# The choice of experts in an expert layer, cut into eight steps between the dot products

## The chip, the cores and the metric

The kernel runs on one core of one Trainium2 chip. The metric is the device time of one execution in microseconds (us); lower is better. The program is a chain of two transformer blocks on 256 tokens of width 2048 in float32, all in one launch.

## The reference, cut to what matters

The first block (four mixers and a convolutional feed-forward layer) and the attention of the second block are untouched. The change lies in the last layer, `peer`, an expert layer with 16384 experts of one row each in two tables, `u` and `v`:

```python
q = (xt @ wq).reshape(T, 8, 2, 128)
s1 = jnp.einsum('thd,nd->thn', q[:, :, 0], subkeys[0])     # 128 scores per token and head, side 1
s2 = jnp.einsum('thd,nd->thn', q[:, :, 1], subkeys[1])     # the same for side 2
v1, i1 = lax.top_k(s1, 16); v2, i2 = lax.top_k(s2, 16)
cand = (v1[..., :, None] + v2[..., None, :]).reshape(T, 8, 256)
sc, ci = lax.top_k(cand, 16)
idx = i1[ci // 16] * 128 + i2[ci % 16]                      # 16 experts per token and head
gate = softmax(sc)
h = gelu(einsum('cd,chkd->chk', x, u[idx]))                 # a dot product with each chosen row of u
out = einsum('chk,chkd->cd', gate * h, v[idx])              # a weighted sum of the chosen rows of v
```

## The kernel before

**Groups.** The 256 tokens are two tiles of 128 (one token per partition), and each tile has 8 heads, so there are 16 groups `g` (0 to 15; 0 to 7 are tile 0). A group has 16 rows `r` of each table: row `r` is, for each of the 128 tokens, the `r`-th chosen expert, 128 different rows of 8 KB gathered from memory. Experts whose first key is one of 20 much-used keys are left out of the gathers and computed densely on TensorE instead (`mark_dense` pushes their index out of bounds).

**Transfers.** GpSimd issues the gathers (L673) in a fixed order: the u row of group g+1, then the v row of group g, for r = 0 to 15. They go into 8 slots in turn, so u rows use four of them and v rows the other four; a gather waits until the row that lay in its slot four values of r earlier has been used. Before the rows of a group GpSimd also waits on `experts`, the choice of the group after the next. SyncE brings the rows of the dense keys in the same stretch.

**VectorE.** It does one dot product per u row (`dot_row`, L2872), adds every fourth v row itself (`add_row`, L2882) and makes the choices. Its order is written out by hand, in the loop over `g` and `r` near the end: for each `r` the dot product of group g+1, then a v row where it is VectorE's, then a piece of a choice, then a scaling of a dense product (L2900).

**Choices.** `CHOICES` says which choices are made during which group: (2, 8), (3, 9), (4, 10), (5, 11), (6, 12), (7, 13) during groups 0 to 5, one each, 14 and 15, during groups 6 and 7, none later. Choices 0 and 1 are made ahead of the loop. A choice has two parts. `choose_sides` finds the 16 largest of the 128 scores of each side with their places, and marks the dense keys. `choose_sums` forms the 256 sums, finds the 16 largest, looks up the two keys of each (`experts_of`, a comparison with an iota, a product and a sum over 16 x 16 for each side), writes `expert` for GpSimd (semaphore `experts`) and the shifted scores for the softmax (semaphore `best_shift`). Each instruction waits for the one before (`link`). The first choice of a group has its sides ahead of r = 0 and its sums behind r = 5, the second its sides behind r = 8 and its sums behind r = 12.

**End of a group.** After r = 15 VectorE does `dots_done` (L2877), which lets ScalarE take the gelu of the 16 dot products (L1121). VectorE then scales the gates of the choices made in that group (`take_gates`, L2890 and L2891; each waits for `best_exp` of that choice), and `weigh` (L2896) multiplies gates and gelu once the gelu is there.

**ScalarE.** In one group its order is: gelu (L1121), 12 diagonal matrices from the row weights (L1126), in groups 0 and 1 four copies of query and score products for two heads, `best_exp` of each choice of the group (L1056, the exponential, which waits for `best_shift`), then the gelu of the dense products (L1137). Exponential and gelu use different tables, so that a table load stands between them.

**TensorE.** It adds 12 of the 16 v rows of a group, each as 8 matmuls with a diagonal matrix (L2012), and between them does other work: queries and scores in groups 0 and 1, the dense score products (L1970) in groups 2 to 6.

Of the kernel before, what the change touches and what calls it, by code (L numbers as in the profile page):

```python
# [6 lines left out]
ALU = mybir.AluOpType  # L7
# [4 lines left out]
X_AXIS = mybir.AxisListType.X  # L12
# [164 lines left out]
def build(nc, a, out, scratch, shifted):  # L177
# [10 lines left out]
    def at(name, n):  # L188

        return sem(name), n + STEP_OF[name][1] if name in STEP_OF else n  # L190
# [3 lines left out]
    tb = lambda name, w=None: tab[:, TAB_AT[name][0]:TAB_AT[name][0] + (w or TAB_AT[name][1])]  # L194
# [103 lines left out]
    def s_blocks(lo, hi):  # L298
# [76 lines left out]
    FEW = TOP // 2  # L375
# [1661 lines left out]
    def _(vec):  # L2037
# [745 lines left out]
        out2_tile(1, 1, 4)  # L2783
        out2_tile(1, 3, 3, "x_done")

        def top16(n, scores, values, places, rest=False):

            for half in range(2):
                r = slice(8 * half, 8 * half + 8)
                for c in range(n if half or not rest else 0):  # L2790
                    ins = vec.max(out=values(c)[:, r], in_=scores(c))
                if half or not rest:
                    link(ins)
                    for c in range(n):
                        ins = vec.max_index(out=places(c)[:, r], in_max=values(c)[:, r], in_values=scores(c))
                    link(ins)
                if half == 0:
                    for c in range(n):
                        ins = vec.match_replace(out=scores(c), in_to_replace=values(c)[:, r], in_values=scores(c), imm_value=-3.0e38)
                    link(ins)  # L2800

        def choose_sides(g, rest=False):
# [3 lines left out]
            val = peer["val"]  # L2806
            if not rest:
                vec.wait_ge(*at("later_out" if t else "score_out", h + 1))
            top16(2, lambda c: scores[:, c, :], lambda c: val[:, c, :], lambda c: at_u[:, c, :], rest)
            link(vec.tensor_copy(peer["at_f"], at_u))  # L2810
# [10 lines left out]
        def experts_of(g, n, lo, shift):  # L2821
# [4 lines left out]
            for s, (op, arg, f, e) in enumerate(((ALU.logical_shift_right, shift, "hi_f", "e1"), (ALU.bitwise_and, n - 1, "lo_f", "e2"))):  # L2826
                link(vec.tensor_scalar(part, pick, arg, None, op))
                link(vec.tensor_copy(peer[f][:, 0, 0:n], part))
                link(vec.tensor_tensor(hot, peer[f][:, 0, 0:n].unsqueeze(2).to_broadcast(wide), tb("iota")[:, 0:n].unsqueeze(1).to_broadcast(wide), ALU.is_equal))
                link(vec.tensor_tensor(hot, hot, peer["at_f"][:, s, 0:n].unsqueeze(1).to_broadcast(wide), ALU.mult))  # L2830
                link(vec.tensor_reduce(peer[e][:, 0, 0:n], hot, X_AXIS, ALU.add))
            e1, own = peer["e1"][:, 0, 0:n], slice(TOP * g + lo, TOP * g + n)
            vec.tensor_copy(peer["pick1"][:, 0, own], e1[:, lo:n])
            link(vec.tensor_copy(peer["pick2"][:, 0, own], peer["e2"][:, 0, lo:n]))
            link(vec.scalar_tensor_tensor(out=e1, in0=e1, scalar=float(P), in1=peer["e2"][:, 0, 0:n], op0=ALU.mult, op1=ALU.add))
            link(vec.tensor_copy(expert[:, 0, TOP * g + lo:TOP * g + n], e1[:, lo:n]), "experts")  # L2836

        def choose_few():

            vec.wait_ge(*at("score_out", 1))  # L2840
            val, best, few = peer["val"], peer["best"][:, 0, 0:FEW], slice(0, FEW)
            for c in range(2):
                ins = vec.max(out=val[:, c, few], in_=peer["score"][:, 0, c])
# [10 lines left out]
            experts_of(0, FEW, 0, 3)  # L2854

        def choose_sums(g, lo=0):
# [5 lines left out]
            top16(1, lambda c: sums, lambda c: best, lambda c: pick_u[:, 0, :])  # L2862
            experts_of(g, TOP, lo, 4)
# [113 lines left out]
        for g in range(GS):  # L2977
            for c in CHOICES[g - 1] if 0 < g <= len(CHOICES) else (0, 1) if g == 0 else ():
                take_gates(c)
            weigh(g)  # L2980
            if g < len(CHOICES):
                choose_sides(CHOICES[g][0])
            if g == HEADS:
                join(0)
            if g == 1:
                vec.wait_ge(*at("rstd_row", 1))
                link(vec.tensor_copy(rstd_rows, ps[:, 7, 0:T]))
            for r in range(TOP):
# [69 lines left out]
```

## Time and profile before

| what | value |
|---|---|
| median of 3 runs | 3155.86 us (3148.78 to 3162.56) |
| profiled execution: time, span | 3153.12 us, 3151.4 us |
| busy in the span: PE, DVE, POOL, ACT | 93%, 66%, 32%, 17% |
| gathers and GpSimd's other transfers (queue q0) | 509.27 MB |
| groups 0 to 5 (two choices each) | 1957.51 to 2433.19 us |
| groups 6 and 7 (one choice each) | 2433.19 to 2579.92 us |
| groups 8 to 15 up to the last gelu (no choice) | 2579.92 to 3097.20 us |

The group limits are the starts of the 16 gelu instructions of L1121 on ScalarE. PE is TensorE, DVE VectorE, ACT ScalarE, POOL GpSimd. PEclk is the granted TensorE clock as a share of full speed, and the DMA share is the mean busy share of the 16 DMA engines. A share of busy time is read stage by stage here: in the expert layer several engines are busy for most of each group, and what counts is which wait ends last.

### The profile page before, as it was taken

The numbers are of one execution on the slowest core, as the hardware profiler recorded it, in microseconds if no ns is written. First come the engines' busy times: TensorE is split into PE (matmuls) and PEld (weight loads), VectorE is DVE, ScalarE is ACT, GpSimd is POOL, SyncE is SP. The second block draws the span as 40 slices with busy tenths as digits, with TensorE's granted clock in tenths as the row PEclk, the third lists the DMA queues.
The fourth block names the chain that finished last, engine by engine and source line by source line (L and its number), as shares of the span: only waits on it lengthen the run. The fifth ranks groups of instructions, "written<-read, shape, count | busy, mean of one in ns | idle before, by whom it ended". The sixth has DMA issues, their size and how long they took to land.

```text
span 3151.4 us, 30727 instructions
## 1 busy us (share of the span) xinstructions
PE 2918.5 (93%) x10523; PEld 1809.1 (57%) x10523; DVE 2078.9 (66%) x3273; ACT 541.6 (17%) x1360; POOL 993.0 (32%) x713
## 2 busy tenths in 40 slices
PE   5999998989999999999999997999999979988897
PEld 2444566578888885444558656555555535543333
DVE  5655467288766665454107759888888787876675
ACT  1000134121111100001007411111111126610001
POOL 2111200000000000000004205666665788885674
PEclk9999989999999999999999998999999989999999
DMA  9999641457554554554550258999999999999997
GB/s 388 346 396 397 235 134 41 172 188 254 186 173 162 170 166 170 175 175 148 159 202 26 95 187 295 377 375 376 361 371 377 370 365 372 374 393 401 381 383 302
DMA packets 256027, 836.80 MB, mean 266 GB/s; under 512 B 33041, under 2 KB 60889, under 8 KB 200153
## 3 DMA queue, kind: packets, MB, share of 16 engines
q0 software_dynamic: 99840, 509.27, 41.3%
q1 hardware_dynamic: 155653, 325.38, 29.7%
q8 instruction: 65, 1.06, 0.1%
q10 hardware_dynamic: 416, 0.66, 0.1%
q14 instruction: 53, 0.43, 0.0%
HBM read 960.35 MB, written 8.44 MB: 307 GB/s over the span
## 4 chain that ended last, share of the span: by engine, by line
PE 63%; DMA 12%; DVE 10%; issue 8%; POOL 4%; ACT 2%; POOLq 0%; DVEq 0%; SPq 0%; ACTq 0%
PE ps L1577 17%; PE ps L1205 12%; PE ps L1623 8%; PE ps L2012 8%; DMA arena<-in_peer_v,proj 7%; PE ps L1247 4%; PE ps L1821 3%; DVE tab L2872 2%; DMA arena<-in_peer_u,proj 2%; PE ps L1997 2%; POOL proj L673 2%; DMA proj<-in_peer_u,proj 2%; POOL arena L673 2%; PE ps L1331 2%; PE ps L1947 1%
## 5 line engine op out<-in xcount | busy, mean ns | idle before, releaser
L2012 PE MATMUL ps<-arena,gates 128*128 128x512 f32 x548 | 298.5, 696 | 121.2 <-DMA arena<-in_peer_v,proj 82.7
L2012 PE MATMUL ps<-proj,gates 128*128 128x512 f32 x864 | 394.0, 599 | 14.5 <-DMA proj<-in_peer_v,proj 14.5
L1205 PE MATMUL ps<-ring,hT 128*128 128x512 f32 (+3 forms) x960 | 372.0, 550 | 1.8 <-DVE arena L2555 1.8
L2872 DVE CUSTOM_DVE_ANT_0 tab<-arena,yT 128x2048 bf16<-128x2048 f32 x128 | 292.4, 2292 | 104.2 <-DMA arena<-in_peer_u,proj 94.5
L2872 DVE CUSTOM_DVE_ANT_0 tab<-proj,yT 128x2048 bf16<-128x2048 f32 x128 | 291.3, 2292 | 87.7 <-DMA proj<-in_peer_u,proj 73.1
L1205 PEld LDWEIGHTS ps<-ring,hT 128*128 128x128 f32 x960 | 179.4, 191 | 191.1 <-issue 164.2
L2012 PEld LDWEIGHTS ps<-arena,gates 128*128 128x128 f32 x548 | 118.0, 223 | 286.4 <-issue 233.1
L673 POOL DMA_INDIRECT arena<-in_peer_u,proj x128 | 205.6, 1606 | 219.8 <-DVE proj L2836 121.2
L2012 PEld LDWEIGHTS ps<-proj,gates 128*128 128x128 f32 x864 | 162.1, 192 | 192.5 <-issue 189.7
L673 POOL DMA_INDIRECT proj<-in_peer_v,proj x128 | 228.6, 1786 | 115.4 <-PE ps L2012 84.5
L643 POOL COPY proj<-proj 128x256 f32 (+1 forms) x16 | 5.9, 394 | 813.4 <-DVE proj L2609 813.4
L1577 PE MATMUL ps<-arena,yT 128*128 128x256 f32 x1056 | 242.3, 379 | 0.0
L673 POOL DMA_INDIRECT arena<-in_peer_v,proj x128 | 208.9, 1632 | 100.1 <-PE ps L2012 58.3
L673 POOL DMA_INDIRECT proj<-in_peer_u,proj x128 | 212.6, 1661 | 63.1 <-issue 37.3
L1577 PEld LDWEIGHTS ps<-arena,yT 128*128 128x128 f32 x1056 | 199.0, 190 | 26.2
L2097 DVE SCALAR_TENSOR_TENSOR arena<-arena,c_col 128x1024 f32<-128x1024 f32 (+1 forms) x120 | 154.2, 1285 | 62.4 <-DMA arena<-in_w_mod 59.4
L1577 PE MATMUL ps<-ring,hT 128*128 128x256 f32 x704 | 166.4, 379 | 1.2 <-ACT hT L713 1.2
L2443 DVE TENSOR_TENSOR arena<-ring 128x512 f32<-128x512 f32 x88 | 61.0, 693 | 148.3 <-PE ps L1577 147.9
L2882 DVE SCALAR_TENSOR_TENSOR x<-arena,proj,x 128x2048 f32<-128x2048 f32 x59 | 138.6, 2350 | 12.6 <-DMA arena<-in_peer_v,proj 12.2
L590 POOL DMA_DIRECT2D arena<-in_w_mod x80 | 57.5, 720 | 280.6 <-PE ps L1205 118.3
L1577 PEld LDWEIGHTS ps<-ring,hT 128*128 128x128 f32 x704 | 133.7, 190 | 20.0 <-ACT hT L713 1.4
L1970 PE MATMUL ps<-hT,ring 128*128 128x256 f32 x640 | 144.7, 379 | 0.0
(550 smaller groups left out, 4406.8 us busy)
## 6 DMA issues: line engine op xcount, KB each, us to landing
arena<-in_w_mod POOLq DMA_DIRECT2D x80, 1024.0 KB, 9.8
ring<-in_ffn_w_gate SPq DMA_DIRECT2D x44, 1024.0 KB, 5.0
ring<-in_ffn_w_up SPq DMA_DIRECT2D x44, 1024.0 KB, 5.0
ring<-in_ffn_w_down SPq DMA_DIRECT2D x88, 512.0 KB, 5.0
ring<-in_w_in SPq DMA_DIRECT2D x40, 1024.0 KB, 10.1
ring<-in_peer_uT SPq DMA_DIRECT2D x20, 1024.0 KB, 8.7
ring<-in_peer_v SPq DMA_DIRECT2D x20, 1024.0 KB, 8.9
ring<-in_w_out SPq DMA_DIRECT2D x16, 1024.0 KB, 5.2
```

Of the source, the lines that this page charges most:

```text
L673: pool_eng.indirect_dma_start(row_slots[n % ROWS], None, table, bass.IndirectOffsetOnAxis(expert[:, 0, TOP * g + r:TOP * g + r + 1], 0), b ...
L1205: ins = pe.matmul(ps[:, 2 * (b % 2) + t, 0:w], lhs[:, KS * (order[s] if between and b == 0 else s) + k, P * t:P * (t + 1)], ring[:, s, k, ...
L1247: ins = pe.matmul(ps[:, 2 * b + t, 0:FIRST], hT[:, KS * q + k, P * t:P * (t + 1)], ring[:, b, k, 0:FIRST], start=(q == 0 and k == 0), stop ...
L1331: ins = pe.matmul(ps[:, bank + t, :], yT[:, KS * OUT1[u][1] + k, P * t:P * (t + 1)], ring[:, u % SLOTS, k, :], start=(start and k == 0), s ...
L1577: ins = pe.matmul(up_ps(m, UP_PLACE[name], 1), tokens(j), weights[:, j, :], start=first and name in UP_FIRST, stop=(q == SLOTS - 1 and j = ...
L1623: return pe.matmul(ps[:, bank[name], :], lhs, rhs, start=(k == 0), stop=(k == HALF_K - 1))
L1821: return pe.matmul(ps[:, bank[name], :], lhs, rhs, start=(k == 0), stop=(k == OUT2_HALF - 1))
L1970: ins = pe.matmul(dense_ps(i), dense_ring(i)[:, P * k:P * (k + 1)], hT[:, k, :], start=(k == 0), stop=(k == KT - 1))
L2012: ins = pe.matmul(ps[:, 4 * t + b, :], diag[:, j, :], row_slots[n % ROWS][:, NB * b:NB * (b + 1)], start=(h == 0 and j == 0), stop=(h == H ...
L2097: ins = vec.scalar_tensor_tensor(out=to, in0=w, scalar=c, in1=to, op0=ALU.mult, op1=ALU.add)
L2872: vec.tensor_tensor_reduce(junk[r % 2], slot, xs[:, g // HEADS], 1.0, 0.0, ALU.mult, ALU.add, peer["h16"][:, 0, r:r + 1]).then_inc(sem(f"f ...
L2882: link(vec.scalar_tensor_tensor(out=x[:, t], in0=row_slots[n % ROWS], scalar=peer["row_weight"][:, 0, TOP * g + r:TOP * g + r + 1], in1=x[ ...
```

## The change

Each choice is cut into eight steps, and a step stands behind each dot product: in group g the first choice takes its steps behind r = 0 to 7, the second behind r = 8 to 15. In groups 6 and 7 the one choice takes r = 0 to 7. The instructions of a choice and their order within it stay the same; the helpers are taken apart so that they can be called step by step. The choices 0 and 1 ahead of the loop keep their places. The steps:

0. `first_sides`: the 8 largest scores of both sides, and their places
1. `other_sides`: take these out, the next 8 largest
2. `all_sides`: the places of these, and a conversion to float
3. `mark_dense`
4. `first_sums`: the 256 sums, the 8 largest, and their places
5. `other_sums`: take these out, the next 8 and their places
6. `keys_of(0)`: the key of side 1
7. `keys_of(1)`, `experts_of` (sets `experts`), `shifted_best` (sets `best_shift`)

```diff
+        def choose_step(g, step):
+
+            if step == 0:
+                first_sides(g)
+            if step == 1:
+                other_sides(g)
+            if step == 2:
+                all_sides(g)
+            if step == 3:
+                mark_dense(TOP)
+            if step == 4:
+                first_sums(g)
+            if step == 5:
+                other_sums(g)
+            if step == 6:
+                keys_of(0, TOP, 4)
+            if step == 7:
+                keys_of(1, TOP, 4)
+                experts_of(g, TOP, 0)
+                shifted_best(g)
...
             weigh(g)
-            if g < len(CHOICES):
-                choose_sides(CHOICES[g][0])
             if g == HEADS:
                 join(0)
...
                 elif r not in by_pe(g):
                     add_row(g, r)
-                if g < len(CHOICES):
-                    if r == 5:
-                        choose_sums(CHOICES[g][0])
-                    if r in (8, 12) and len(CHOICES[g]) > 1:
-                        (choose_sides if r == 8 else choose_sums)(CHOICES[g][1])
+                if g < len(CHOICES) and r < FEW * len(CHOICES[g]):
+                    choose_step(CHOICES[g][r // FEW], r % FEW)
```

`FEW` is 8. The rest of the diff moves the bodies of `top16`, `choose_sides`, `choose_sums` and `experts_of` into these smaller functions without a change in what they issue.

## Rows read from the trace of the kernel before

**Rows 1.** Busy time by stretch: groups 0-5, 6-7, 8-15; columns in the first line
```profile
core 0: us, PE busy (x) PEld busy (x) DVE busy (x) ACT busy (x) POOL busy (x), PEclk, DMA share, GB/s
1957.51:2433.19 475.68, 437.03 (x1378) 263.66 (x1378) 418.80 (x796) 53.16 (x141) 299.30 (x191) 0.96 0.95 369
2433.19:2579.92 146.73, 121.66 (x320) 63.27 (x320) 117.63 (x175) 15.57 (x39) 110.90 (x65) 0.93 0.95 369
2579.92:3097.20 517.28, 463.60 (x1392) 231.51 (x1393) 382.75 (x394) 135.49 (x371) 389.29 (x224) 0.95 0.98 385
```

**Rows 2.** Waits of VectorE in groups 0 to 5: us in total, times, longest
```profile
DVE tab L2872 <- DMA arena<-in_peer_u,proj: 20.4, 10, 5.4
DVE tab L2872 <- DMA proj<-in_peer_u,proj: 16.2, 8, 3.5
```

**Rows 3.** Waits of GpSimd in groups 0 to 5
```profile
POOL proj L673 <- PE ps L2012: 57.0, 25, 5.1
POOL arena L673 <- PE ps L2012: 34.4, 14, 6.2
POOL arena L673 <- DVE proj L2872: 30.7, 8, 7.0
...
POOL proj L673 <- DVE proj L2872: 8.2, 2, 6.1
```

**Rows 4.** Timeline of VectorE: choice 5 in group 3, start and duration first
```profile
2195.55 0.49 DVE L2791 MAX8 arena<-arena 128x8 f32<-128x128 f32 x2
...
2200.06 2.29 DVE L2872 CUSTOM_DVE_ANT_0 tab<-arena,yT 128x2048 bf16<-128x2048 f32 x1
...
2221.92 0.42 DVE L2861 TENSOR_TENSOR arena<-arena 128x256 f32<-128x256 f32 x1
...
2226.67 0.42 DVE L2827 TENSOR_SCALAR proj<-proj 128x16 uint32<-128x16 uint32 x1
...
2229.62 0.42 DVE L2900 TENSOR_TENSOR ring<-ps,vrows 128x256 f32<-128x256 f32 x1
```

**Rows 5.** Timeline of GpSimd: three gathers of group 3
```profile
2226.12 1.00 POOL L673 DMA_INDIRECT proj<-in_peer_v,proj  x1 [1.96 <-PE ps L2012]
2233.17 2.29 POOL L673 DMA_INDIRECT proj<-in_peer_u,proj  x1 [6.05 <-DVE proj L2872]
2235.76 1.97 POOL L673 DMA_INDIRECT proj<-in_peer_v,proj  x1 [0.30 <-issue]
```

**Rows 6.** Busy time by stretch, two pieces of group 3 (columns as in rows 1)
```profile
2233.00:2236.00 3.00, 2.88 (x7) 1.44 (x8) 3.00 (x3) 0.00 (x0) 2.52 (x2) 1.00 0.77 325
2269.00:2272.00 3.00, 3.00 (x15) 2.64 (x15) 3.00 (x3) 0.00 (x0) 2.66 (x2) 1.00 0.05 19
```

**Rows 7.** Timeline of TensorE in group 3
```profile
2246.96 3.60 PE L2012 MATMUL ps<-proj,gates 128*128 128x512 f32 x8
2255.38 6.73 PE L2012 MATMUL ps<-arena,gates 128*128 128x512 f32 x8 [4.82 <-DMA arena<-in_peer_v,proj]
2261.94 3.62 PE L1970 MATMUL ps<-hT,ring 128*128 128x256 f32 x16
```

**Rows 8.** Timeline of ScalarE: the end of group 3
```profile
2263.37 0.31 ACT L1056 ACTIVATE proj<-proj,stat 128x16 f32<-128x16 f32 x1 [33.34 <-DVE proj L2864]
...
2263.79 1.28 ACT L1137 ACT_TABLE_LOAD   x1
2265.08 1.37 ACT L1137 ACTIVATE ring<-ring 128x256 f32<-128x256 f32 x4
2273.17 0.22 ACT L1121 ACTIVATE proj<-proj 128x16 f32<-128x16 f32 x1 [6.72 <-DVE proj L2877]
```

**Rows 9.** Timeline of VectorE: from group 2 to group 3
```profile
2191.65 2.35 DVE L2882 SCALAR_TENSOR_TENSOR x<-arena,proj,x 128x2048 f32<-128x2048 f32 x1
2194.14 0.17 DVE L2877 SCALAR_TENSOR_TENSOR proj<-proj 128x16 f32<-128x16 f32 x1
...
2195.34 0.18 DVE L2896 TENSOR_TENSOR proj<-proj 128x16 f32<-128x16 f32 x1
```

More of the change, by code:

```diff
@@ L2784, in _ @@
         out2_tile(1, 3, 3, "x_done")
[L2786 to L2800, printed above, removed]
@@ L2802, in choose_sides, with largest, places_of @@
-        def choose_sides(g, rest=False):
+        def largest(scores, values, half):
+            for score, value in zip(scores, values):
+                ins = vec.max(out=value[:, 8 * half:8 * half + 8], in_=score)
+            link(ins)
+        def places_of(scores, values, places, half):
+            r = slice(8 * half, 8 * half + 8)
+            for score, value, place in zip(scores, values, places):
+                ins = vec.max_index(out=place[:, r], in_max=value[:, r], in_values=score)
+            link(ins)
@@ L2804, in choose_sides, with without_largest, sides_of @@
+        def without_largest(scores, values):
+            for score, value in zip(scores, values):
+                ins = vec.match_replace(out=score, in_to_replace=value[:, 0:8], in_values=score, imm_value=-3.0e38)
+            link(ins)
+        def sides_of(g):
             t, h = g // HEADS, g % HEADS
             scores = peer["score"][:, h] if t == 0 else later[:, 2 * h:2 * h + 2, :]
-            val = peer["val"]
+            return [scores[:, c, :] for c in range(2)], [peer["val"][:, c, :] for c in range(2)], [at_u[:, c, :] for c in range(2)]
@@ new lines, in first_sides, with other_sides, all_sides @@
+        def first_sides(g):
+            scores, values, places = sides_of(g)
+            vec.wait_ge(*at("later_out" if g >= HEADS else "score_out", g % HEADS + 1))
+            largest(scores, values, 0)
+            places_of(scores, values, places, 0)
+        def other_sides(g):
+            scores, values, _ = sides_of(g)
+            without_largest(scores, values)
+            largest(scores, values, 1)
+        def all_sides(g):
+            places_of(*sides_of(g), 1)
+            link(vec.tensor_copy(peer["at_f"], at_u))
@@ L2807, in choose_sides @@
+        def choose_sides(g, rest=False):
             if not rest:
-                vec.wait_ge(*at("later_out" if t else "score_out", h + 1))
-            top16(2, lambda c: scores[:, c, :], lambda c: val[:, c, :], lambda c: at_u[:, c, :], rest)
-            link(vec.tensor_copy(peer["at_f"], at_u))
+                first_sides(g)
+            other_sides(g)
+            all_sides(g)
             mark_dense(TOP)
@@ L2819, in mark_dense, with keys_of @@
             link(vec.scalar_tensor_tensor(out=first, in0=marked, scalar=float(CODE), in1=first, op0=ALU.mult, op1=ALU.add))
-        def experts_of(g, n, lo, shift):
+        def keys_of(side, n, shift):
+            op, arg, f, e = ((ALU.logical_shift_right, shift, "hi_f", "e1"), (ALU.bitwise_and, n - 1, "lo_f", "e2"))[side]
             wide = [P, n, n]
@@ L2825, in experts_of @@
             pick, part = pick_u[:, 0, 0:n], part_u[:, 0, 0:n]
[L2826 to L2831, printed above, removed]
+            link(vec.tensor_scalar(part, pick, arg, None, op))
+            link(vec.tensor_copy(peer[f][:, 0, 0:n], part))
+            link(vec.tensor_tensor(hot, peer[f][:, 0, 0:n].unsqueeze(2).to_broadcast(wide), tb("iota")[:, 0:n].unsqueeze(1).to_broadcast(wide), ALU.is_equal))
+            link(vec.tensor_tensor(hot, hot, peer["at_f"][:, side, 0:n].unsqueeze(1).to_broadcast(wide), ALU.mult))
+            link(vec.tensor_reduce(peer[e][:, 0, 0:n], hot, X_AXIS, ALU.add))
+        def experts_of(g, n, lo):
             e1, own = peer["e1"][:, 0, 0:n], slice(TOP * g + lo, TOP * g + n)
@@ L2853, in choose_few, with first_sums @@
             link(vec.max_index(out=pick_u[:, 0, few], in_max=best, in_values=sums))
-            experts_of(0, FEW, 0, 3)
-        def choose_sums(g, lo=0):
+            for side in range(2):
+                keys_of(side, FEW, 3)
+            experts_of(0, FEW, 0)
+        def first_sums(g):
             val, best = peer["val"], peer["best"][:, g, :]
@@ L2861, in choose_sums, with other_sums, shifted_best @@
             link(vec.tensor_tensor(sums.rearrange("p (i j) -> p i j", i=TOP), val[:, 0, :].unsqueeze(2).to_broadcast(wide), val[:, 1, :].unsqueeze(1).to_broadcast(wide), ALU.add))
-            top16(1, lambda c: sums, lambda c: best, lambda c: pick_u[:, 0, :])
-            experts_of(g, TOP, lo, 4)
-            link(vec.tensor_tensor(peer["weight"][:, 0, TOP * g:TOP * (g + 1)], best, best[:, 0:1].to_broadcast([P, TOP]), ALU.subtract), "best_shift")
+            largest([sums], [best], 0)
+            places_of([sums], [best], [pick_u[:, 0, :]], 0)
+        def other_sums(g):
+            sums, best = peer["sum"][:, 0, :], peer["best"][:, g, :]
+            without_largest([sums], [best])
+            largest([sums], [best], 1)
+            places_of([sums], [best], [pick_u[:, 0, :]], 1)
+        def shifted_best(g):
+            best = peer["best"][:, g, :]
+            link(vec.tensor_tensor(peer["weight"][:, 0, TOP * g:TOP * (g + 1)], best, best[:, 0:1].to_broadcast([P, TOP]), ALU.subtract), "best_shift")
+        def choose_sums(g, lo=0):
+            first_sums(g)
+            other_sums(g)
+            for side in range(2):
+                keys_of(side, TOP, 4)
+            experts_of(g, TOP, lo)
+            shifted_best(g)
+        def choose_step(g, step):
+            if step == 0:
+                first_sides(g)
+            if step == 1:
+                other_sides(g)
+            if step == 2:
+                all_sides(g)
+            if step == 3:
+                mark_dense(TOP)
+            if step == 4:
+                first_sums(g)
+            if step == 5:
+                other_sums(g)
+            if step == 6:
[3 more added lines that the diff above has]
+                experts_of(g, TOP, 0)
+                shifted_best(g)
         def dot_row(g, r):
```

## The prediction

> **What bounds the kernel now.** Only groups 0 to 7 of the expert layer can change, so I first read the busy time by stretch for three pieces of that layer [rows 1]. In groups 0 to 5, where two choices are made per group, a group takes 475.68 / 6 = 79.3 us. Three resources are nearly full at once: the DMA engines are busy for 0.95 of it, VectorE for 418.80 / 475.68 = 88%, and TensorE for 92%. In groups 8 to 15, where no choice is made, the DMA share is 0.98 and the rate 385 GB/s against 369 GB/s. So the layer is close to the limit of its transfers in both stretches, and what is missing in the early one is 0.03 of the DMA time.
>
> Then I looked for who lets the DMA engines go idle. The view of waits shows that VectorE waits in groups 0 to 5 for u rows only, 20.4 + 16.2 = 36.6 us in 18 waits [rows 2]. GpSimd, which issues the gathers, waits 57.0 + 34.4 us for TensorE to free a v slot and 30.7 + 8.2 = 38.9 us for VectorE to free a u slot, the latter in only 10 waits [rows 3]. Few and long waits point to something in lumps. The timeline shows the lump: the sums of choice 5 hold VectorE from 2221.92 to 2229.62, 7.70 us in which no dot product frees a slot [rows 4]. GpSimd has its last gather before it at 2226.12 and the next one only at 2233.17, after 6.05 us of waiting for the dot product [rows 5]. The DMA share right behind is 0.77, and at the end of the same group, after TensorE in its turn waited 4.82 us for a late v row and then ran the row in 6.73 us instead of 3.60 us, it is 0.05 for 3 us [rows 6, 7]. The late transfers come back as waits of the consumers. That is a loop of lumps between three engines, none of which is short of time on average by itself.
>
> **The change, part by part.**
>
> *What is removed and added.* No instruction is removed or added. A choice costs VectorE 2200.06 - 2195.55 = 4.51 us for the sides and 7.70 us for the sums [rows 4], 12.2 us together, and there are 14 such choices in the loop, before and after. There is a cost of zero for the cuts: every instruction of a choice waits for the one before by itself already, so a dot product between two of them adds no wait. VectorE's time without its waits for u rows in groups 0 to 5 is 475.7 - 36.6 = 439 us, 73.2 us per group.
>
> *What is moved: smoothing.* The four steps of the sides are 4.51 / 4 = 1.1 us each on average, steps 4 to 6 are (2226.67 - 2221.92) / 3 = 1.6 us each, and step 7 is 2229.62 - 2226.67 = 2.95 us [rows 4]. The longest pause between two dot products that comes from choosing falls from 7.70 us to 2.95 us, and the block of 4.51 us at the start of a group, ahead of the first dot product, goes. A value of r then costs VectorE about 73.2 / 16 = 4.6 us, evenly, against 79.3 / 16 = 5.0 us now. What is late next is the transfers themselves. I size the gain by them: the DMA engines work 0.95 x 475.68 = 451.9 us in groups 0 to 5; at the share of 0.98 that groups 8 to 15 reach [rows 1] this takes 461.1 us, a gain of 14.6 us. From below the gain is bounded by nothing (the pauses cost nothing if the transfers are late for another cause), from above by VectorE's 439 us. I take 14.6 us because groups 8 to 15 are the same loop with the same slots and no lumps. In groups 6 and 7 the single choice makes one block of each kind; the same step gives 146.73 x (1 - 0.95 / 0.98) = 4.5 us, of which I take 2 us, because VectorE is busy for only 80% there and its lumps matter less.
>
> *What is moved: the end of a group.* This is the part that costs. Step 7 of the second choice stands behind r = 15, the last thing ahead of `dots_done`; before, it stood behind r = 12. ScalarE's queue is in order: `best_exp` of that choice waits for `best_shift`, and behind it stand the table load, the dense gelus, and then the gelu (L1121) of the next group, for which VectorE waits at `weigh` and TensorE through the diagonals. Before, that queue was empty when `dots_done` came: ScalarE had been idle for 6.72 us [rows 8], and from `dots_done` to `weigh` VectorE took 2195.34 - 2194.14 = 1.20 us [rows 9]. After, the queue starts when step 7 ends. From the exponential to the end of four dense gelus it is 2265.08 + 1.37 - 2263.37 = 3.08 us, plus 0.22 us for the gelu and about 0.1 us of hand-over, 3.4 us [rows 8]; so `weigh` comes 2.2 us later in groups 3 to 5. In group 2 there are three dense gelus, a third of a microsecond less: 1.9 us. In groups 0 and 1 there are none: 0.42 + 1.28 + 0.22 + 0.1 = 2.0 us, so 0.8 us each. The sum is 3 x 2.2 + 1.9 + 2 x 0.8 = 10.1 us. In groups 6 and 7 the exponential comes behind r = 7 and nothing is late.
>
> Is that on the path? VectorE's time becomes 439 + 10.1 = 449 us, still below the 461.1 us of the transfers, so on average it hides behind them: the eight slots hold rows that are on their way meanwhile. The margin is thin in groups 2 to 5, (461.1 - 449) / 6 = 2 us per group, and TensorE starts its rows later too and may run its first one at the lower level, 6.73 us for 3.60 us, as it did after a wait of 4.82 us [rows 7]. So I charge 1 us for each of these four groups, 4 us; the bounds are 0 and 10.1 us. TensorE itself has room: 12 rows of 3.60 us and 8 half products of 3.62 us [rows 7] are 72 us in a group of groups 2 to 5, at most, as these overlap at their ends.
>
> *Other queues.* No DMA is issued from the moved code. GpSimd waits on `experts` for the choice of the group after the next when it starts a group; it runs at most four values of r ahead of the dot products, at about r = 12, and the first choice of a group now ends behind r = 7 (before, r = 5), the second is needed six groups later. The scores that a choice needs are written two groups earlier or more. Neither wait ends last.
>
> *A rule against the change.* In the trace a gather's instruction takes 1.00 us while VectorE makes a choice and 2.29 us while it does a dot product [rows 5]. The Trainium skill, page "SBUF — State Buffer", section "SBUF: two separate sides", says that VectorE and GpSimd share one port pair as an exclusive lock, and that a transfer issued by GpSimd waits for its descriptors while VectorE holds it. By that rule the clear stretches of 4.5 and 7.7 us, in which GpSimd can issue several gathers, would be worth keeping, and the sum would be that of rival B below. The two durations agree with the rule as a price; whether it decides is worked out there from rows alone.
>
> **The sum.** -14.6 - 2 + 4 = -12.6 us against the profiled execution: 3153.1 - 12.6 = 3140.5 us. The median of the runs lies 2.7 us above the profiled execution, so I forecast 3143 us.
>
> **The rivals.**
>
> *A, the lumps were not the cause, and the end of a group is paid.* For it: GpSimd's larger wait is for TensorE, 91.4 us against 38.9 us [rows 3], and TensorE's rows come in their own uneven pattern, with a pause every fourth row, that the change does not touch. Against it: TensorE's waits follow late v rows, which GpSimd issues in order behind the blocked u rows. Then nothing is gained and 0 to 10.1 us are lost: 3156 to 3166 us. Chance 0.18.
>
> *B, slower: the gathers lose their clear stretches.* With a step of 1.1 us between two dot products a gather of 1.00 us hardly fits, so that nearly each one runs into a dot product or an addition and takes 2.3 us, with 0.3 us between two [rows 5]. 32 gathers are then 32 x 2.6 = 83.2 us, 3.9 us more than a group takes now, and GpSimd becomes the bound: +23 us over six groups, 3179 us. It decides once the mean gather exceeds 79.3 / 32 - 0.3 = 2.18 us; now it is 299.30 / 191 = 1.57 us [rows 1]. Against it: steps 4 to 7 leave room, VectorE's waits leave room, and in groups 8 to 15 a mean of 389.29 / 224 = 1.74 us was enough for 0.98 of the DMA time [rows 1]. Chance 0.14.
>
> *C, the transfers come fully even.* The eight groups move 369 GB/s for 622.4 us; at the 385 GB/s of groups 8 to 15 [rows 1] they need 596.5 us, 25.9 us less: 3130 us. For it: smooth slots keep the DMA queue deep. Against it: VectorE with the longer end of a group would have to run without any wait in groups 2 to 5. Chance 0.18.
>
> **How the numbers follow.** The forecast has the remaining 0.50, with a range of its own from 3134 to 3152 us. About 0.5%, 15.8 us, is what a measurement of this kernel can tell from no change, so "faster" begins below 3140 us, "slower" above 3172 us. Faster: C whole and a third of the forecast's case, 0.18 + 0.17 = 0.35. Slower: B, 0.14. The same: 0.51. The range for 8 in 10 goes from 3124 us, C less the scatter of the runs (6 us), to 3168 us, the end of A; it leaves out B and a little at the lower end.
>
> **What would show it.** Right: GpSimd's waits for dot products in groups 0 to 5 fall from 38.9 us to under 15 us, with none above 3 us; the DMA share rises from 0.95 to 0.97 or more; VectorE's busy time stays; `weigh` follows `dots_done` by about 3.4 us in groups 3 to 5 and 1.2 us from group 6 on, the exponential of the second choice standing right ahead of the dense gelus. Wrong: a mean gather above 2.1 us (B), or a DMA share that stays at 0.95 with GpSimd still waiting over 90 us for TensorE (A).

## The result: slower by 0.4%, lost at the ends of the groups

The changed kernel takes 3169.43 us (median of 8 runs, 3163.58 to 3177.48) against 3156.6 us before (8 runs, 3148.21 to 3163.39). The ratio is 1.0043, with a 95% interval from 1.0028 to 1.0058. So it is slower by about 13 us, just above the upper end of the range I gave (3168 us). The difference is smaller than the 0.5% that the prediction named as the least one to tell from no change, but the interval excludes no change, and the sign is the other one from the forecast. (A ratio is estimated together with its interval and is not exactly the quotient of the two medians.)

The busy time by stretch of the changed kernel, with the columns of [rows 1], again for groups 0 to 5, 6 and 7, and the rest (here a group is counted from the first diagonal matrix on ScalarE to that of the next group), and then groups 0 to 5 of the kernel before, counted in the same way:

```profile
1959.39:2448.51 489.12, 436.76 (x1378) 264.08 (x1378) 416.73 (x797) 52.70 (x142) 320.31 (x193) 0.95 0.93 362
...
2448.51:2592.29 143.78, 121.43 (x320) 62.98 (x320) 116.40 (x173) 15.56 (x39) 103.01 (x61) 0.93 0.95 365
...
2592.29:3109.80 517.51, 464.39 (x1393) 231.89 (x1394) 382.29 (x391) 135.29 (x370) 388.61 (x223) 0.95 0.98 384
```

```profile
1958.88:2434.46 475.58, 437.03 (x1378) 263.66 (x1378) 418.70 (x797) 53.16 (x142) 299.20 (x191) 0.96 0.95 369
```

Groups 0 to 5 took 475.58 us before, so they are 13.5 us longer; groups 6 and 7 are 2.4 us shorter (146.19 us before) and the rest is within 1 us of before (516.55 us). These are one profiled execution of each kernel, 3163.58 us and 3153.12 us. VectorE's busy time in groups 0 to 5 hardly moved (416.73 us against 418.70 us). The DMA share fell from 0.95 to 0.93, where I had forecast 0.97 or more. The time that is lost is time in which the DMA engines did less.

Who waited? The view of waits of the changed kernel in groups 0 to 5, TensorE, VectorE and GpSimd (us in total, times, longest), the lines that answer to [rows 2, 3]:

```profile
PE ps L2012 <- ACT gates L1126: 51.7, 6, 18.5
PE ps L2012 <- DMA arena<-in_peer_v,proj: 11.1, 7, 4.2
PE ps L2012 <- DMA proj<-in_peer_v,proj: 2.3, 3, 1.0
...
DVE tab L2942 <- DMA proj<-in_peer_u,proj: 37.4, 25, 4.6
DVE proj L2966 <- ACT proj L1121: 10.0, 6, 2.1
...
POOL proj L673 <- PE ps L2012: 67.0, 29, 4.6
POOL arena L673 <- DVE proj L2942: 28.5, 7, 6.4
...
POOL arena L673 <- PE ps L2012: 17.2, 7, 4.0
POOL proj L673 <- DVE proj L2942: 1.9, 1, 1.9
```

and of TensorE in the kernel before, in its groups 0 to 5:

```profile
PE ps L2012 <- DMA arena<-in_peer_v,proj: 27.0, 10, 5.6
PE ps L2012 <- ACT gates L1126: 25.8, 5, 18.5
PE ps L2012 <- DMA proj<-in_peer_v,proj: 0.6, 2, 0.3
```

One wait has doubled: TensorE waits 51.7 us in place of 25.8 us for the diagonal matrices (L1126), the first thing that the row weights of a group release. 18.5 us of both is the first group, which is the same in every kernel here. Part of it is an exchange, since TensorE's waits for v rows fall from 27.6 us to 13.4 us; both kinds together rise from 53.4 us to 65.1 us, by 11.7 us, which is near the 13.5 us that the stretch is longer. VectorE's wait at `weigh` (L2966, ScalarE's gelu) is new, 10.0 us in 6 times. VectorE's waits for u rows are more and shorter, 25 in place of 18, but not less in total (37.4 us against 36.6 us in [rows 2]).

This is the end of group 3 in the changed kernel, VectorE and then ScalarE:

```profile
2278.09 2.35 DVE L2952 SCALAR_TENSOR_TENSOR x<-arena,proj,x 128x2048 f32<-128x2048 f32 x1
2280.59 0.17 DVE L2851 TENSOR_SCALAR proj<-proj 128x16 uint32<-128x16 uint32 x1
...
2283.41 0.18 DVE L2947 SCALAR_TENSOR_TENSOR proj<-proj 128x16 f32<-128x16 f32 x1
...
2286.66 0.17 DVE L2966 TENSOR_TENSOR proj<-proj 128x16 f32<-128x16 f32 x1 [2.09 <-ACT proj L1121]
```

```profile
2283.41 0.31 ACT L1056 ACTIVATE proj<-proj,stat 128x16 f32<-128x16 f32 x1 [36.71 <-DVE proj L2904]
...
2283.83 1.28 ACT L1137 ACT_TABLE_LOAD   x1
2285.12 1.33 ACT L1137 ACTIVATE ring<-ring 128x256 f32<-128x256 f32 x4
2286.36 0.20 ACT L1121 ACTIVATE proj<-proj 128x16 f32<-128x16 f32 x1
```

Behind the last v row (2278.09) comes the last step of the second choice, 2.82 us, and behind that ScalarE's queue: exponential, table load, four dense gelus, the gelu. `weigh` starts 3.25 us after `dots_done` (L2947), against 1.20 us in [rows 9], so 2.05 us later. The step and this delay together are 4.9 us.

And this is what TensorE makes of it: its first row in groups 1 to 6 (the wait before it in brackets), in the changed kernel and then before:

```profile
2044.03 6.51 PE L2012 MATMUL ps<-arena,gates 128*128 128x512 f32 x8 [9.18 <-ACT gates L1126]
2126.97 6.01 PE L2012 MATMUL ps<-arena,gates 128*128 128x512 f32 x8 [8.66 <-ACT gates L1126]
2209.16 3.70 PE L2012 MATMUL ps<-arena,gates 128*128 128x512 f32 x8 [1.59 <-ACT gates L1126]
2287.33 6.04 PE L2012 MATMUL ps<-arena,gates 128*128 128x512 f32 x8 [6.46 <-ACT gates L1126]
2367.66 5.14 PE L2012 MATMUL ps<-arena,gates 128*128 128x512 f32 x8 [7.28 <-ACT gates L1126]
2448.96 5.45 PE L2012 MATMUL ps<-arena,gates 128*128 128x512 f32 x8 [5.58 <-ACT gates L1126]
```

```profile
2038.67 5.86 PE L2012 MATMUL ps<-arena,gates 128*128 128x512 f32 x8 [5.65 <-DMA arena<-in_peer_v,proj]
2116.32 6.30 PE L2012 MATMUL ps<-arena,gates 128*128 128x512 f32 x8 [4.61 <-ACT gates L1126]
2196.00 3.70 PE L2012 MATMUL ps<-arena,gates 128*128 128x512 f32 x8 [1.60 <-ACT gates L1126]
2276.43 3.70 PE L2012 MATMUL ps<-arena,gates 128*128 128x512 f32 x8 [0.55 <-ACT gates L1126]
2355.65 3.70 PE L2012 MATMUL ps<-arena,gates 128*128 128x512 f32 x8 [0.55 <-ACT gates L1126]
2434.91 5.40 PE L2012 MATMUL ps<-arena,gates 128*128 128x512 f32 x8 [3.62 <-ACT gates L1126]
```

Before, TensorE waited for 1.6 us or less at three of the six ends, and for 3.6 to 5.7 us at the other three (in group 1 for a v row). Now it has finished its rows and is idle for 5.6 to 9.2 us at five of six ends. After such a wait the first row takes 5.14 to 6.51 us in place of 3.70 us, at a granted clock of 0.56 to 0.72 over the row, where it is 1.00 in group 3; so a part of each runs at the lower of the clock's two levels (0.50 from 2044 to 2049 us, in group 1). The same is seen before in groups 1, 2 and 6.

The slots come free that much later as well. VectorE's own first dot product stands behind `weigh`, and TensorE's first row behind the diagonals. GpSimd, whose queue is in order, waits for both, here at the start of group 1 in the changed kernel:

```profile
2047.12 1.00 POOL L673 DMA_INDIRECT arena<-in_peer_u,proj  x1 [6.44 <-DVE proj L2942]
2051.34 2.63 POOL L673 DMA_INDIRECT arena<-in_peer_v,proj  x1 [3.22 <-PE ps L2012]
```

At the starts of groups 1, 2, 4, 5 and 6 it waits 3.8 to 6.4 us for the dot product and then 2.3 to 3.2 us for the next slot, and the transfers of the group start with a hole. The busy time by stretch (columns as in [rows 1]) shows it for the first 30 us of groups 1 and 2, in the kernel before and then in the changed one:

```profile
2036.94:2066.94 30.00, 28.27 (x89) 17.82 (x90) 25.04 (x48) 3.61 (x12) 17.66 (x12) 0.90 0.98 378
2115.87:2145.87 30.00, 29.55 (x87) 17.56 (x88) 26.40 (x55) 4.90 (x13) 20.18 (x14) 0.90 0.92 342
```

```profile
2043.58:2073.58 30.00, 29.55 (x92) 18.64 (x93) 26.92 (x50) 3.62 (x12) 15.31 (x11) 0.90 0.83 309
2126.52:2156.52 30.00, 29.55 (x88) 17.59 (x89) 26.92 (x50) 4.90 (x13) 16.24 (x11) 0.91 0.81 291
```

In groups 4 and 5 the DMA share of the first 30 us is 0.81 and 0.81, against 0.98 and 0.97 before. Group 3, the one whose first row TensorE waited for only 1.59 us, starts at 0.96, against 0.98 before.

### The profile page after: what moved, and what is told of

The parts are those of the page before. It is cut to its first block, busy times and chain, and to the rows that moved or that the text cites. A ratio compares the mean times of both kernels' runs of the same rounds, so it can differ in the third digit from the quotient of the medians.

```text
span 3161.5 us, 30738 instructions
## 1 busy us (share of the span) xinstructions
PE 2913.6 (92%) x10523; PEld 1806.5 (57%) x10523; DVE 2076.2 (66%) x3273; ACT 541.1 (17%) x1360; POOL 1008.4 (32%) x713
## 4 chain that ended last, share of the span: by engine, by line
PE 66%; DMA 12%; DVE 9%; issue 6%; POOL 4%; ACT 2%; POOLq 0%; DVEq 0%; ACTq 0%
PE ps L1577 17%; PE ps L1205 12%; PE ps L2012 10%; PE ps L1623 8%; DMA arena<-in_peer_v,proj 6%; DMA proj<-in_peer_u,proj 4%; PE ps L1247 4%; PE ps L1821 3%; DVE tab L2942 2%; PE ps L1970 2%; PE ps L1997 2%; POOL proj L673 2%; POOL arena L673 2%; PE ps L1331 2%; PE ps L1344 1%
## 5 line engine op out<-in xcount | busy, mean ns | idle before, releaser
L673 POOL DMA_INDIRECT arena<-in_peer_v,proj x128 | 223.9, 1749 | 110.2 <-PE ps L2012 67.5
```

The source lines that it names most:

```text
L673: pool_eng.indirect_dma_start(row_slots[n % ROWS], None, table, bass.IndirectOffsetOnAxis(expert[:, 0, TOP * g + r:TOP * g + r + 1], 0), b ...
```

## Experiments

Two theories stood after this reading. **T:** the end of a group is the loss: VectorE's late step and ScalarE's queue behind it reach TensorE. **G** (rival B of the prediction): the gathers lose the clear stretches in which VectorE does no wide operation. The ratios below are to runs of the kernel before that were taken beside each experiment (medians of 3153.95 to 3156.6 us), with 95% intervals. "Waits for the diagonals" are TensorE's, in groups 0 to 5, with the 18.5 us of the first group in all of them; the last column adds its waits for v rows there. Both come from one profiled execution each.

| kernel | us | ratio | waits for the diagonals, us | with waits for v rows, us |
|---|---|---|---|---|
| before (first comparison) | 3156.6 | 1 | 25.8 | 53.4 |
| changed | 3169.43 | 1.0043 (1.0028 to 1.0058) | 51.7 | 65.1 |
| e1, last step behind r = 14 | 3157.42 | 1.0009 (0.9998 to 1.0021) | 40.3 | 57.0 |
| e2, exponential a group later | 3159.9 | 1.0016 (1.0004 to 1.0029) | 42.2 | 58.1 |
| e3, blocks of before, last step late | 3170.99 | 1.0059 (1.0045 to 1.0074) | 50.3 | 61.3 |
| e4, six places | 3147.28 | 0.9972 (0.9960 to 0.9984) | 26.3 | 50.9 |
| e5, six places, early gelu | 3147.08 | 0.9977 (0.9965 to 0.9989) | 27.9 | 50.8 |
| e6, before, early gelu | 3159.39 | 1.0015 (1.0002 to 1.0028) | 36.6 | 53.4 |
| e7, six places, one earlier | 3147.39 | 0.9977 (0.9968 to 0.9987) | 29.4 | 51.1 |
| e8, six places, late shift | 3148.1 | 0.9981 (0.9968 to 0.9994) | 38.4 | 50.2 |
| e9, six places, late last step alone | 3152.87 | 0.9999 (0.9989 to 1.0010) | 44.8 | 54.4 |
| e10, six places, two later | 3150.24 | 0.9984 (0.9975 to 0.9994) | 26.8 | 53.4 |

### The last step one place earlier, and the queue by itself (e1, e2)

e1 changes one place of sixteen. In the cuts of code here `...` stands for lines left out, and `TOP` is 16. A new function `steps_at` gives the steps behind each dot product:

```diff
+            pairs = [(FEW * n + step, c, step) for n, c in enumerate(CHOICES[g]) for step in range(FEW)]
+            return [(c, step) for place, c, step in pairs if min(place, TOP - 2) == r]
...
-                if g < len(CHOICES) and r < FEW * len(CHOICES[g]):
-                    choose_step(CHOICES[g][r // FEW], r % FEW)
+                for c, step in steps_at(g, r):
+                    choose_step(c, step)
```

> The changed kernel with one thing altered: the last step of the second choice stands behind r = 14 (together with the step before it) in place of r = 15, so that dots_done follows the last v row directly and ScalarE can do the exponential, the table load and the dense gelus during r = 15. Theory T (the end of a group: TensorE has nothing to do until the new row weights are there, and starts slowly): TensorE's waits for the diagonals in groups 0 to 5 fall from 51.7 us to about 26 us as before the change, and the time falls from 3169 us by 10 us or more, to 3145 to 3158 us. Theory G (the gathers lose their clear stretches to the dot products that now alternate with short steps): 15 of 16 places stay as they are, so 3166 to 3170 us, with TensorE's waits for the diagonals shorter but waits for v rows longer by as much.

e2 leaves VectorE's places alone and moves ScalarE's work (on VectorE `take_gates` of the second choice moves a group later with it):

```diff
-            if g < len(CHOICES):
-                for c in CHOICES[g]:
-                    best_exp(c)
+            for c in (CHOICES[g - 1][1:] if 0 < g <= len(CHOICES) else ()) + (CHOICES[g][:1] if g < len(CHOICES) else ()):
+                best_exp(c)
...
-            for c in CHOICES[g - 1] if 0 < g <= len(CHOICES) else (0, 1) if g == 0 else ():
+            for c in ((0, 1) if g == 0 else (CHOICES[g - 2][1:] if 1 < g <= len(CHOICES) + 1 else ()) + (CHOICES[g - 1][:1] if g <= len(CHOICES) else ())):
                 take_gates(c)
```

> The changed kernel, in which ScalarE's exponential of the second choice of a group (and VectorE's scaling of its gates) is done one group later, so that at the end of a group the gelu no longer stands behind an exponential, a table load and up to four dense gelus. The last step of the choice stays behind r = 15. Theory T, with ScalarE's queue as its part: weigh follows dots_done by 1.2 us again in place of about 2.3 to 3.2 us; the time falls by some 10 us of the 12.8 us lost if the queue is the whole, by 3 to 6 us (3163 to 3166 us) if the 2.95 us of the last step on VectorE is the larger part. Theory G: no change, 3167 to 3171 us.

e1 gives back most of the loss: 1.0009. e2 gives back 1.0043 - 1.0016 = 0.27%, some 9 us, where I had expected 3 to 6 us or 10 us (the two intervals just touch); VectorE's wait at `weigh` is gone from its list. Both speak for T: neither touches the other fifteen places, to which G puts the loss. In both the waits for the diagonals stay near 40 us, so T's "about 26 us" for e1 was a miss: VectorE reaches the end of a group after TensorE even with nothing behind r = 15. In e1 two steps, 6 and 7, now stand together behind r = 14.

### The late step alone, in the kernel before (e3)

```diff
+            first, second = CHOICES[g][0], CHOICES[g][1:]
+            found = [(first, step) for step in range(4, 8)] if r == 5 else []
+            for c in second:
+                found += [(c, step) for step in {8: range(0, 4), 12: range(4, 7), 15: (7,)}.get(r, ())]
+            return found
...
+            if g < len(CHOICES):
+                for step in range(4):
+                    choose_step(CHOICES[g][0], step)
```

These lines stand in the changed kernel and put its blocks back where they were before; only the last step of the second choice stays behind r = 15, and with it comes ScalarE's queue.

> The kernel before with its blocks, and one thing of the change alone: the last step of the second choice (the second key, the expert numbers, the shift of the scores; 2.95 us) is moved from behind r = 12 to behind r = 15. Theory T: TensorE's waits for the diagonals grow by 3 to 5 us at each of five or six ends of a group, and the time rises from 3156 us by 8 to 20 us, to 3164 to 3176 us, without any smoothing. Theory G: the gathers keep their clear stretches, so no change, 3154 to 3159 us.

This is the decisive run. The clear stretches are there (4.5 us for the sides, 7.7 us for the sums of the first choice, some 4.8 us for the rest of the second), nothing is smoothed, and moving 2.95 us of work three places on costs 0.59% (0.45% to 0.74%), as much as the whole change or more. Its waits, of VectorE at `weigh` and of TensorE for the diagonals, are those of the changed kernel:

```profile
DVE proj L2966 <- ACT proj L1121: 10.0, 6, 2.1
...
PE ps L2012 <- ACT gates L1126: 50.3, 6, 18.5
```

The mean gather in groups 0 to 5 is 302.27 / 193 = 1.57 us, what it was before the change. So G is not needed for a loss of this size.

### The steps without the end: six places (e4)

```diff
+            places = (0, 0, 1, 1, 2, 3, 4, 5)
+            return [(c, step) for n, c in enumerate(CHOICES[g]) for step in range(FEW) if 7 * n + places[step] == r]
```

> The changed kernel with each choice in six places in place of eight: steps 0 and 1 together, 2 and 3 together, then 4, 5, 6 and 7 by themselves; the first choice behind r = 0 to 5, the second behind r = 7 to 12, nothing behind r = 6 and r = 13 to 15. The longest pause of the dot products stays 2.95 us, and the choice is done as early as in the kernel before. Theory T with a gain from smoothing as forecast: the end of a group costs what it did before, and 3140 to 3150 us. Theory T without a gain from smoothing: as before the change, 3153 to 3160 us. Theory G: still slower than before, 3162 to 3170 us.

With steps 0 and 1, and 2 and 3, taken together, the second choice ends behind r = 12, as it did before the change. This kernel beats both the kernel before and the changed one: 0.9972, about 9 us less than before. So smoothing does bring something; the time is in the slower part of what T with a gain expected. The busy time of groups 0 to 5, and of the first 30 us of groups 1 and 2, in e4:

```profile
1961.26:2429.46 468.20, 435.14 (x1378) 263.34 (x1378) 421.08 (x797) 53.15 (x142) 308.26 (x190) 0.96 0.96 376
```

```profile
2039.66:2069.66 30.00, 28.73 (x92) 18.20 (x93) 28.01 (x59) 3.61 (x12) 17.27 (x12) 0.91 0.96 377
2118.41:2148.41 30.00, 29.36 (x87) 17.58 (x88) 28.82 (x59) 5.29 (x15) 21.28 (x14) 0.91 0.96 370
```

The hole at the start of these groups is gone (0.96 against 0.83 and 0.81 in the changed kernel), and groups 0 to 5 take 468.20 us against 475.58 us before and 489.12 us after.

### Can the end be shortened further? (e5, e6, e7)

e5 and e6 call `dots_done` ahead of VectorE's last v row, in e4 and in the kernel before; e7 moves the second choice of e4 one place ahead (`6 * n` for `7 * n`).

```diff
                 if g + 1 < GS:
                     dot_row(g + 1, r)
+                    if r == TOP - 1:
+                        dots_done(g + 1)
...
-            if g + 1 < GS:
-                dots_done(g + 1)
```

> The kernel with each choice in six places, and dots_done called right behind the dot product of r = 15, ahead of VectorE's own v row of r = 15, so that ScalarE takes the gelu during that addition of 2.35 us. Theory T (what stands between the last dot product and the row weights is paid by TensorE): weigh comes up to 1 us earlier after the addition (the hand-over to ScalarE and back, about 0.5 us, is hidden; the addition itself still stands ahead of weigh), so 3 to 8 us less than the 3147 us of six places alone over 15 ends of a group: 3139 to 3145 us. Rival (the ends of groups are now covered by late v rows, and TensorE waits for the diagonals only where VectorE is late anyway): 3145 to 3150 us, no difference.

> The kernel before, with nothing of the change, and dots_done called right behind the dot product of r = 15, ahead of VectorE's own v row. Theory T: the end of a group gets some tenths of a microsecond shorter for TensorE, 0 to 8 us less than before, 3148 to 3156 us. Rival (the end of a group in the kernel before is covered): 3153 to 3158 us.

> Six places per choice, the second choice one place earlier than in the run with six places (behind r = 6 to 11 in place of 7 to 12). If what counts is that VectorE has its extra work behind it early in the group, so that its last dot products run ahead of TensorE's last rows: 0 to 5 us less than 3147 us, TensorE's waits for the diagonals at or below 26 us. If evenness counts more (a pause more without a step at the end, a step more in a row at the start): 3147 to 3153 us, with VectorE's waits for u rows larger at the end of a group.

None gains. e5 and e7 cannot be told from e4. For e5 that is what its rival said: what is left of the end of a group is covered there. e7 fits its second expectation, at its fast edge: no gain, waits for the diagonals of 29.4 us, and VectorE's waits for u rows at 26.5 us in place of 19.4 us in e4. e6 misses both of its expectations slightly on the slow side, with waits for the diagonals of 36.6 us in place of 25.8 us, made up by shorter waits for v rows (53.4 us in all, as before). In its profile the loss does not lie in groups 0 to 5, which take 474.00 us (475.58 us before), but from group 8 on, 578.5 us to the end against 570.8 us; why stays open.

### The parts of the end in the six places (e8, e9)

e8 moves one instruction of 0.17 us, the shift of the scores, to behind r = 15, so that only ScalarE's queue is late. e9 moves the whole last step and empties the queue as in e2, so that only VectorE is late. First e8:

```diff
                 experts_of(g, TOP, 0)
+            if step == 8:
                 shifted_best(g)
...
+            return found + [(c, 8) for n, c in enumerate(CHOICES[g]) if (5, TOP - 1)[n] == r]
```

and e9, beside the lines of e2:

```diff
+            return [(c, step) for n, c in enumerate(CHOICES[g]) for step in range(FEW) if (TOP - 1 if n and step == 7 else 7 * n + places[step]) == r]
```

> Six places per choice, and one instruction of the second choice moved from behind r = 12 to behind r = 15: the shift of the scores (0.18 us on VectorE), on which ScalarE's exponential waits. So VectorE's work stays where it is, and ScalarE's queue at the end of a group is that of the changed kernel: exponential, table load, dense gelus, then the gelu that weigh waits for. Theory T with the queue as a cause of its own: VectorE waits some 10 us at weigh in six ends of a group, TensorE's waits for the diagonals rise from 26 us to 35 us or more, and the time rises from 3147 us to 3152 to 3160 us. If the queue alone is hidden by rows that TensorE still has: 3146 to 3150 us.

> Six places per choice, and the whole last step of the second choice (2.95 us on VectorE) moved from behind r = 12 to behind r = 15, with ScalarE's exponential of that choice done one group later, so that its queue is empty at the end of a group. This is the price of VectorE's step alone. Theory T: the last dot products come 2.95 us earlier and weigh at the same time as in six places, so little or nothing: 3146 to 3152 us, TensorE's waits for the diagonals within 4 us of 26 us. If the step behind the last dot product costs by its place: 3152 to 3160 us.

In e8 VectorE waits 10.1 us at `weigh` and TensorE 38.4 us for the diagonals, as expected, but the time hardly moves: 0.9981 against 0.9972, intervals that overlap. In e9 TensorE waits 44.8 us and the ratio is 0.9999, some 8 us more than e4, where theory T had little or nothing; 3152.87 us is at the edge of the other expectation, a step that costs by its place. So with six places the late step is the larger part, and the queue costs when it comes on top of a late step: 9 us in the changed kernel (e2), about nothing behind an early VectorE (e8). As far as kernels of six and eight places can be compared, the two don't add up as a sum of two prices. The wait for the diagonals is no price by itself either: e1, e2 and e8 have nearly the same (38 to 42 us) and lie at 1.0009, 1.0016 and 0.9981. The last column of the table shows why. In e8 TensorE waits 12.1 us more for the diagonals than in e4 and 12.8 us less for v rows, so that nothing is lost; in e1 and e2 the two kinds together are 6 to 7 us more than in e4. TensorE's busy time in groups 0 to 5 is 432 to 439 us in every kernel, so it is the sum of its waits that goes with the length of the stretch. That sum names no cause, but it shows whether a wait was new or only changed its name.

### Eight places or the lateness? (e10)

Against e4:

```diff
-            return [(c, step) for n, c in enumerate(CHOICES[g]) for step in range(FEW) if 7 * n + places[step] == r]
+            return [(c, step) for n, c in enumerate(CHOICES[g]) for step in range(FEW) if 9 * n + places[step] == r]
```

> Six places per choice as in the run with six places, but the second choice two places later, behind r = 9 to 14, so that it ends where the run with the last step behind r = 14 ends (3157 us), which has eight places per choice. If the 10 us between those two runs come from the lateness of VectorE's work in the group: 3153 to 3159 us, TensorE's waits for the diagonals near 40 us. If they come from the number of places (eight short steps against six longer ones, with the gathers that run into dot products): 3145 to 3150 us, those waits near 26 us and a shorter mean gather than with eight places.

The waits stay at 26.8 us and the ratio is 0.9984 (0.9975 to 0.9994), which cannot be told from e4 and lies below e1 (0.9998 to 1.0021). So ending the choice two places later costs little, 0.12% of the 0.37% between e4 and e1 by the middle values, and most of the 0.37% comes from something else. The second expectation put that to the number of places; its waits came true, and the time, 3150.24 us, lies at the edge of its 3145 to 3150 us. The run doesn't isolate the number, though: e1 has two steps behind r = 14, 1.6 + 2.95 = 4.5 us, where e10 has one of 2.95 us, so VectorE is also later in e1. The mean gather, 302.69 / 190 = 1.59 us here and 317.87 / 192 = 1.66 us in e1, doesn't settle it either: with six places it is 308.26 / 190 = 1.62 us in e4 and 317.73 / 193 = 1.65 us in e9. VectorE's waits for u rows are 26.8 us against 33.9 us in e1. So why e1 does worse than e10 stays open between the number of places, with G as a smaller effect, and the longer end.

## Why the prediction was wrong, point by point

**The view of the stretch was right, the size of the gain was not.** The lumps do cost: taken out without a late end, they give about 9 us (e4). The DMA share of groups 0 to 5 rises from 0.95 to 0.96 there, not to the 0.98 that I borrowed from groups 8 to 15. By the profiles, the term of 14.6 us for groups 0 to 5 is 475.58 - 468.20 = 7.4 us in e4, half of it; the 2 us for groups 6 and 7 is 2.4 us in the changed kernel. Groups 8 to 15 are also not quite the same loop without lumps, as I had called them: from group 11 on TensorE adds 9 of the 16 v rows and VectorE 7.

**The cost of the cuts, zero, agrees with the traces.** VectorE's busy time in the stretch is 416.73 us after and 418.70 us before, and its dot products wait less for its own earlier instructions than before (1.1 us against 3.6 + 1.4 = 5.0 us).

**The lateness was sized right and charged wrong.** I worked out 10.1 us of waiting at `weigh` and the trace shows 10.0 us in 6 waits; for group 3, 3.4 us from `dots_done` to `weigh`, and it is 3.25 us. The step that failed is "so on average it hides behind them", with the charge of 4 us. I compared VectorE's new total of 449 us with the 461.1 us of the transfers. But an average says nothing on the ends of the groups, where TensorE can add no v row of the new group and VectorE starts no further dot product before `weigh`. The chain that ends there holds the last dot product, the v row, the 2.95 us of step 7, which I never counted as part of it, and the queue. I costed step 7 as VectorE's time, which did not change, and not as a delay of the others. TensorE's waits for the diagonals rise by 51.7 - 25.8 = 25.9 us, of which 11.7 us are left when its shorter waits for v rows are taken off. The transfers do not cover that: their slots come free behind `weigh`, GpSimd waits there for 3.8 to 6.4 us at five of six ends, and the DMA share at the start of a group falls to 0.81. In place of 4 us the late step costs 0.59%, some 19 us, in the kernel before (e3), and its last place alone 1.0043 - 1.0009 = 0.34%, some 11 us, in the changed one (e1). Against e4, the changed kernel pays 1.0043 - 0.9972 = 0.71%, some 22 us, for where its steps stand; the part of it between e4 and e1 has no shown cause.

**The lower clock was named, and its price is not shown.** Five of the six first rows take 5.14 to 6.51 us in place of 3.70 us, where before three of them took 5.40 to 6.30 us. That comes to 32.85 us for the six against 28.66 us. But TensorE's busy time over groups 0 to 5 is the same (436.76 us against 437.03 us), as slow rows behind waits for v rows inside groups 1 to 5 became fewer, two in place of four. No run isolates it.

**Rival A** came nearest in time (3156 to 3166 us), with half of its reason: the end is paid, but the lumps were a cause as well. Its sign did not come as written: the DMA share fell to 0.93, and GpSimd waits 67.0 + 17.2 = 84.2 us for TensorE, not over 90 us.

**Rival B** asked for a mean gather above 2.18 us; it is 320.31 / 193 = 1.66 us. The two durations of a gather in [rows 5] are 1.00 us and 2.29 us. The Trainium skill (page "SBUF — State Buffer", section "SBUF: two separate sides") says that VectorE and GpSimd share a port pair as an exclusive lock. The two durations agree with that as a price, but no run here shows that the lock is the reason. The mean gather does rise by 0.09 us, but e3, with its clear stretches and 1.57 us, has the highest time of all. So longer gathers do not decide here.

**Rival C** did not come: no kernel reached 3130 us.

**Of the signs that I named,** GpSimd's waits for dot products fell only from 38.9 us to 28.5 + 1.9 = 30.4 us, not below 15 us; I had read them as lumps alone, and the longest left (6.4 us) is the one behind `weigh` at the start of group 1. The DMA share fell in place of rising. The signs on VectorE's busy time and on the order and timing at `weigh` came as said, but for 0.73 us in place of 1.2 us from group 6 on; they show only that the change did what it was built to do.

## What to carry to other kernels

Spreading work evenly helps only up to the point where another engine takes its start from the end of the sequence: what stands between the last result and that start can be paid by that engine, and by everything that waits for a slot behind it, even if the spread engine's own total is unchanged (e3), unless the engine that waits still has other work (e8). Before a step is moved late, follow its semaphore into the in-order queue of the engine that it wakes, and count what stands behind it there (here a table load and four activations ahead of the one that was wanted). An average that leaves room does not by itself hide a wait at a fixed point of each round; cost such a point for each engine that has to pass it. And when a wait grows, look whether another wait of the same engine shrank: only the sum is lost time.

## What the runs showed of the hardware

After a wait of 5.6 to 9.2 us TensorE took 5.14 to 6.51 us for eight matmuls, at a granted clock of 0.56 to 0.72, that take 3.70 us at 1.00 after a wait of 0.55 to 1.6 us; after 3.62 us and 4.61 us (kernel before) it took 5.40 us and 6.30 us, at 0.68 and 0.58. In e4 waits of 2.90 us and 2.91 us were followed by rows of 6.69 us and 3.67 us, so the length of the wait alone does not tell. So a long idle end of a round can cost a second time in its first row, which frees the first slot.

Of the 191 gathers of groups 0 to 5 in the kernel before, the 97 that start while VectorE does a small operation or none take GpSimd 0.99 to 1.07 us each; the 74 that start during a dot product take 2.24 us at the median, and the 20 that start during the addition of a v row 1.97 us.
